# A two-layer decoder step: key products and decay masks of the delta tiles, side-job points, and the loads ahead of each layer

## What was changed

Four things change. (1) `x_prompt` is loaded as four tiles with semaphores of their own, the identity (128 columns of the constants) follows the first tile, and the other constants are issued after the first weight slot. (2) The rows of the convolution taps get a place of their own in `qkv_raw`, so their load for the second layer is issued ahead of that layer's weights; their transposes come after the fourth norm tile instead of before the first. The two buffers of normed rows and one junk output move with them. (3) In a delta tile ScalarE copies qT and bT out. VectorE multiplies each decay matrix by its sign mask before the key products are there, multiplies N and NT by the products first, and then signals TensorE; U, T, aT, and the masked A32 and A64 follow. (4) The side jobs get fixed points, the same in every tile; point 1 is gone.

```diff
--- before.py
+++ after.py
@@ -147,15 +147,14 @@
     return OUT_ORDER.index(t)
 
 
-SIDE_POINTS = tuple(range(11)) + (12, 14)
 NSIDE = 6 + STEPS + 3
+SIDE_AT = [(t, point) for t in range(NP) for point in (0, 2, 3, 4, 5, 6, 8, 10, 12) if t == NP - 1 or point != 4]
+assert len(SIDE_AT) == NSIDE
 
 
 def beside(t, point):
 
-    points = NP * len(SIDE_POINTS)
-    at = len(SIDE_POINTS) * t + SIDE_POINTS.index(point)
-    return [n for n in range(NSIDE) if n * points // NSIDE == at]
+    return [n for n in range(NSIDE) if SIDE_AT[n] == (t, point)]
 
 
 def side_jobs(n):
@@ -192,13 +191,11 @@
                 jobs = side_jobs(n)
                 a.extend(jobs[0])
                 v.extend(jobs[1])
-        a += [("cg", t), ("D", t), ("DT", t)]
-        v += [("qT", t), ("kT", t), ("bT", t)]
+        a += [("cg", t), ("D", t), ("DT", t), ("qT", t), ("bT", t)]
+        v += [("kT", t)]
         if t < NP:
             side(0)
         v += [("AA", t), ("AT0", t), ("AT1", t)]
-        if t < NP:
-            side(1)
         a += [("N2", t)]
         v += [("N2T", t)]
         if t < NP:
@@ -316,7 +313,8 @@
 
 
 
-        hst = [qkv_raw[:, D * (3 + i):D * (3 + i) + D] for i in range(2)]
+        hst = [qkv_raw[:, 2560 + D * i:2560 + D * i + D] for i in range(2)]
+        state_rows = qkv_raw[0:28, 4608:4608 + CCH]
 
         cut = Cut(work)
         XW = 3 + SEQ + 7 * DB
@@ -326,7 +324,7 @@
         taps = cut(NCT * 28).rearrange("p (c n) -> p c n", c=NCT)
         tail = cut(NCT * 27).rearrange("p (c n) -> p c n", c=NCT)
         tail_rows = proj_raw[0:27, NP * PW + BK:NP * PW + BK + CCH]
-        state_rows = proj_raw[0:28, 0:CCH]
+
         zeros = proj_raw[:, 5 * D:6 * D]
         conv_rows = proj_raw[0:NS, CCH:2 * CCH]
         g_final = hst[0]
@@ -385,7 +383,7 @@
         rowsT = [cut(KT * CAP) for _ in range(2)]
         got = [proj_raw[:, D * i:D * i + D] for i in range(2 * NT)]
         w_route = qkv_raw[:, 3840:3840 + KT * 36].rearrange("p (k n) -> p k n", k=KT)
-        junk1, junk2 = qkv_raw[:, 2 * D:3 * D], qkv_raw[:, 2 * D:3 * D]
+        junk1, junk2 = work[:, 0:D], qkv_raw[:, 2 * D:3 * D]
         cut = Cut(qkv_raw)
         hid = [cut(128) for _ in range(2)]
         gate_act = [cut(128) for _ in range(2)]
@@ -425,7 +423,8 @@
             return keep[name]
 
         consts_loaded = lasting("consts_loaded")
-        x_loaded = lasting("x_loaded")
+        ident_loaded = lasting("ident_loaded")
+        x_loaded = [lasting(f"x_loaded{t}") for t in range(NT)]
         zeros_ready = lasting("zeros_ready")
         slot_full = [lasting(f"slot_full{i}") for i in range(4)]
         small_set = lasting("small_set")
@@ -645,10 +644,11 @@
         @block.sync
         def _(sp):
             sp.wait_ge(small_set, 1)
-            sp.dma_start(x[:, 0:NP, :], ins["x_prompt"].rearrange("b (t p) d -> p (b t) d", p=128)).then_inc(x_loaded, 16)
-            sp.dma_start(x[0:NS, NP, :], ins["x_sample"].rearrange("b s d -> (b s) d")).then_inc(x_loaded, 16)
-            sp.dma_start(consts[:, :], c_dram).then_inc(consts_loaded, 16)
-
+            for t in range(NP):
+                sp.dma_start(x[:, t, :], ins["x_prompt"].rearrange("b (t p) d -> t p (b d)", p=128)[t]).then_inc(x_loaded[t], 16)
+                if t == 0:
+                    sp.dma_start(consts[:, 0:128], c_dram[:, 0:128]).then_inc(ident_loaded, 16)
+            sp.dma_start(x[0:NS, NP, :], ins["x_sample"].rearrange("b s d -> (b s) d")).then_inc(x_loaded[NP], 16)
 
             def used_up(n):
                 if n < 3:
@@ -684,7 +684,9 @@
 
             gain_load(0)
             conv_loads(0)
-            for n in range(3):
+            stream(0, 0)
+            sp.dma_start(consts[:, 128:NCONST], c_dram[:, 128:NCONST]).then_inc(consts_loaded, 16)
+            for n in range(1, 3):
                 stream(0, n)
             for L in range(DEPTH):
                 s = of_layer[L]
@@ -762,6 +764,7 @@
                     down_load(e, e)
                 if L + 1 < DEPTH:
                     gain_load(L + 1)
+                    conv_loads(L + 1)
                     for n, e in ((0, NE - 4), (1, NE - 2)):
                         sp.wait_ge(s.act_filled, A0 + 2 * e + 2)
                         stream(L + 1, n)
@@ -776,8 +779,6 @@
                         sp.dma_start(got[2 * t + k][0:ROWS[t], :], y_rows[at:at + 2 * ROWS[t], :].rearrange("(p c) d -> p (c d)", c=2)).then_inc(gathered[2 * t + k], 16)
                 if L + 1 < DEPTH:
                     stream(L + 1, 2)
-                    sp.wait_ge(got_used, L * NT + 1)
-                    conv_loads(L + 1)
             for t in range(NT):
                 sp.wait_ge(fin_row, t + 1)
                 if t < NP:
@@ -858,7 +859,6 @@
                 act.wait_ge(s.root_asked, roots[0])
                 act.activation(ap, ap, ACT.Sqrt).then_inc(s.root_ready, 1)
 
-            act.wait_ge(x_loaded, 32)
 
             def enter(L):
 
@@ -866,6 +866,8 @@
                     if t < NT:
                         if L:
                             act.wait_ge(got_used, (L - 1) * NT + t + 1)
+                        else:
+                            act.wait_ge(x_loaded[t], 16)
                         if L * NT + t:
                             act.wait_ge(row_squared, L * NT + t)
                         act.activation(junk1[0:ROWS[t]], x[0:ROWS[t], t, :], ACT.Square, accum_out=ssq[0:ROWS[t], t:t + 1]).then_inc(row_squared, 1)
@@ -986,12 +988,16 @@
                         bank = get((label, t))
                         act.activation(dst[0:r, 0:CH * w], bank[0:r, 0:CH * w], ACT.Exp).then_inc(s.act_drained, 1)
 
+                    kq = KQ_[:, 0:6 * r].rearrange("p (g m n) -> p g m n", g=3, m=2)
+                    for label, m in (("qT", 1), ("bT", 0)):
+                        bank = get((label, t))
+                        act.activation(kq[:, :, m, :], hd(bank[:, 0:3 * r], 3), ACT.Copy).then_inc(s.act_drained, 1)
+
                     def out(label, dst, n=CW, rr=r):
                         bank = get(label)
                         act.activation(dst[0:rr, 0:n], bank[0:rr, 0:n], ACT.Copy).then_inc(s.act_drained, 1)
                     if t < NP:
                         side(t, 0)
-                        side(t, 1)
                     out(("N2", t), N2_, CH * w)
                     if t < NP:
                         side(t, 2)
@@ -1142,6 +1148,7 @@
                     mm = tr(bank[:, r * gg:r * gg + r], src[:, 128 * gg:128 * gg + 128])
                 mm.then_inc(done, 1)
             side(0)
+            after(("kT", t))
             after(("bT", t))
             kq = KQ_[:, 0:6 * r].rearrange("p (g m n) -> p g m n", g=3, m=2)
 
@@ -1293,18 +1299,12 @@
                 base = HOME[n] * SLOT + at
                 return ring[:, base:base + k * cols].rearrange("p (k n) -> p k n", k=k)
 
-            pe.wait_ge(consts_loaded, 16)
+            pe.wait_ge(ident_loaded, 16)
             for L in range(DEPTH):
                 s = of_layer[L]
                 if L:
                     pe.wait_ge(of_layer[L - 1].act_drained, A0 + 2 * NE)
                     pe.wait_ge(of_layer[L - 1].vec_drained, V0 + 2 * NE)
-                pe.wait_ge(taps_loaded, L * 32 + 32)
-                bank, done = job(("tapsT",))
-                for c in range(NCT):
-                    mm = tr(bank[:, 28 * c:28 * c + 28], state_rows[:, 128 * c:128 * c + 128])
-                mm.then_inc(done, 1)
-
                 for t in range(NT):
                     pe.wait_ge(s.rows_ready, t + 1)
                     r = ROWS[t]
@@ -1313,7 +1313,16 @@
                         for k in range(4):
                             mm = tr(bank[:, k * r:k * r + r], hst[t % 2][0:r, 4 * h + k::KT])
                         mm.then_inc(done, 1)
+                    if t == NT - 2:
+                        pe.wait_ge(taps_loaded, L * 32 + 32)
+                        bank, done = job(("tapsT",))
+                        for c in range(NCT):
+                            mm = tr(bank[:, 28 * c:28 * c + 28], state_rows[:, 128 * c:128 * c + 128])
+                        mm.then_inc(done, 1)
                 after(("norm1", NT - 1, 1))
+                if L == 0:
+                    pe.wait_ge(consts_loaded, 16)
+
                 def sample_rows(bank, w):
 
                     n4 = w.shape[2] // 4
@@ -1783,36 +1792,35 @@
             dve.tensor_tensor(hd(rw_[0:r]), hd(kb_[0:r]), inner(ex_cg[0:r, 0:CH], 64), ALU.mult)
             dve.tensor_tensor(hd(qd_[0:r]), hd(q), inner(ex_cg[0:r, 0:CH], 64), ALU.mult)
             dve.tensor_tensor(hd(kd_[0:r]), hd(k), inner(ex_cg[0:r, CH:2 * CH], 64), ALU.mult).then_inc(s.delta_w, 1)
-            kq = KQ_[:, 0:6 * r].rearrange("p (g m n) -> p g m n", g=3, m=2)
-            bank = get(("qT", t))
-            kept(dve.tensor_copy(kq[:, :, 1, :], hd(bank[:, 0:3 * r], 3)))
             bank = get(("kT", t))
             for hh in range(2):
                 p = slice(64 * hh, 64 * hh + 64)
```

(44 more changed lines are left out.)

## The computation

```python
h = rmsnorm(x, norm1_g)
au, av, bq, bk, bv, cq, ck, cv, cz, cb, ca = split_cols(h @ w_in)
...
qkv, conv_state = short_conv(jnp.concatenate([cq, ck, cv], axis=-1), conv_buf, c_conv_w)
...
decay = jnp.exp(jnp.where(incl, cg[..., :, None] - cg[..., None, :], -jnp.inf))
a_mat = jnp.where(strict, bb[..., :, None] * jnp.einsum('...id,...jd->...ij', kb, kb) * decay, 0.0)
rhs = jnp.concatenate([bb[..., None] * vb, (bb * jnp.exp(cg))[..., None] * kb], axis=-1)
sol = lax.linalg.triangular_solve(a_mat + jnp.eye(chunk, dtype=jnp.float32), rhs,
                                  left_side=True, lower=True, unit_diagonal=True)
...
attn = jnp.einsum('...id,...jd->...ij', qb, kb) * decay
```

## The kernel as it stood

| what | before |
|---|---|
| median of 3 runs | 1839.42 us (1837.28 to 1840.15) |
| profiled execution: its time, its span | 1845.39 us, 1843.6 us |
| PE busy | 1547.8 us, 84% |
| DVE busy | 621.2 us, 34% |
| ACT busy | 382.5 us, 21% |
| mean granted clock | 0.896 |
| DMA | 337.22 MB, mean 183 GB/s |

### One profiled run, no edit

The page is one execution under the profiler, slowest core; times in us unless marked ns, Lnnn a source line. Parts: engine busy times, 40 slices in busy tenths (PEclk is TensorE's granted clock), DMA queues, the critical chain, the costliest instruction groups (busy, mean ns, idle before and its releaser), DMA issues. The chain is left out here.

```text
span 1843.6 us, 31250 instructions
## 1 busy us (share of the span) xinstructions
PE 1547.8 (84%) x12952; PEld 1016.9 (55%) x12952; DVE 621.2 (34%) x1609; ACT 382.5 (21%) x947; POOL 148.1 (8%) x185
## 2 busy tenths in 40 slices
PE   5999978888879799888479999788889797987782
PEld 3466666777545454544244756667765455554451
DVE  2442235674422311111234422366653133111114
ACT  3212132231521111111222120323305111111112
POOL 0000000000000122222100000000000001222210
PEclk9999988896889799999879998789959897999996
DMA  7140120002691599999711401200027835999994
GB/s 289 48 148 2 61 98 2 2 2 81 201 353 66 189 385 392 398 399 398 284 30 47 149 17 45 97 2 2 2 80 241 314 122 211 388 393 395 399 396 189
DMA packets 107115, 337.22 MB, mean 183 GB/s; under 512 B 33660, under 2 KB 57468, under 8 KB 82284
## 3 DMA queue, kind: packets, MB, share of 16 engines
q1 hardware_dynamic: 87708, 305.80, 44.2%
q0 software_dynamic: 12464, 25.92, 4.0%
q10 hardware_dynamic: 6816, 3.67, 0.7%
HBM read 313.25 MB, written 37.80 MB: 190 GB/s over the span
## 5 line engine op out<-in xcount | busy, mean ns | idle before, releaser
L1656 PE MATMUL bank<-ring,proj_raw 128*64 128x256 f32 x1536 | 200.8, 416 | 46.9 <-DMA ring<-in_w 45.1
L1400 PE MATMUL bank<-ring,hT_raw 128*128 128x384 f32 (+2 forms) x768 | 228.0, 460 | 0.0
L1400 PEld LDWEIGHTS bank<-ring,hT_raw 128*128 128x128 f32 x768 | 148.4, 194 | 77.3 <-issue 3.3
L1656 PEld LDWEIGHTS bank<-ring,proj_raw 128*64 128x64 f32 x1536 | 126.9, 144 | 106.1 <-issue 57.6
L2314 DVE TENSOR_TENSOR qkv_raw<-qkv_raw,bank 128x128 f32<-128x128 f32 x64 | 18.4, 287 | 432.5 <-ACT qkv_raw L1070 432.5
L1337 PE MATMUL bank<-hT_raw,ring 128*128 128x512 f32 x288 | 128.9, 601 | 0.0
L1561 PE MATMUL bank<-ring,hT_raw 128*128 128x512 f32 x256 | 113.6, 597 | 0.0
L825 POOL DMA_INDIRECT proj_raw<-h_rows,idx x64 | 61.1, 955 | 647.7 <-DVE idx L1963 378.5
L1116 PE MATMUL bank<-work 64*64 64x64 f32 (+1 forms) x1608 | 66.6, 241 | 37.6 <-DVE work L1813 26.2
L1676 PE MATMUL bank<-ring,proj_raw 128*64 128x512 f32 x384 | 92.9, 604 | 1.3 <-issue 1.3
L1337 PEld LDWEIGHTS bank<-hT_raw,ring 128*128 128x128 f32 x288 | 54.0, 193 | 62.3 <-issue 61.5
(11 more groups left out here) (322 smaller groups left out, 2145.3 us busy)
## 6 DMA issues: line engine op xcount, KB each, us to landing
ring<-in_w SPq DMA_DIRECT2D x144, 1024.0 KB, 23.2
work<-in_w SPq DMA_DIRECT2D x32, 1024.0 KB, 21.4
proj_raw<-in_w SPq DMA_DIRECT2D x16, 1024.0 KB, 29.4
ring<-in_w_in SPq DMA_DIRECT2D x10, 1536.0 KB, 16.9
ring<-in_cache_win_k SPq DMA_DIRECT2D x12, 768.0 KB, 5.5
ring<-in_cache_win_v SPq DMA_DIRECT2D x12, 768.0 KB, 6.5
ring<-in_w_out SPq DMA_DIRECT2D x4, 2048.0 KB, 16.4
proj_raw<-y_rows SPq DMA_DIRECT2D x16, 512.0 KB, 7.2
```

Source lines behind the costliest of these rows:

```text
L1400: mm = pe.matmul(bank[0:ROWS[t], 0:w.shape[2]], hT[:, k, 128 * t:128 * t + ROWS[t]], w[:, k, :], start=k == 0, stop=k == KT - 1)
L1656: mm = pe.matmul(bank[CAP * j:CAP * j + CAP, 0:256].rearrange("p (w f) -> p w f", w=2), rowsT[k % 2][:, CAP * c:CAP * c + CAP], w13[:, :, ...
```

## Measured

Change in run time: -3.7%.

The change made the kernel faster: 1769.0 us against 1839.05 us (medians of 4 runs each, 1766.12 to 1777.54 and 1837.28 to 1840.15). The ratio is 0.9628, with a 95% interval of 0.9591 to 0.9664. It is 70 us less, where 34 were forecast. The profiled execution after took 1777.54 us, the slowest of its four, with a span of 1775.7 us.

The account below looks back on a forecast made before the run. TensorE's waits in the three places changed were taken to be on the path, with later stages shifting along. 1839.4 less 5 (start), 8 (between layers) and 21 (delta tiles) gave 1805 us, range 1795 to 1818.

Parts of the forecast that it names:

- The wait: Delta tile, TensorE idle 3.81 us between key products and squaring: VectorE's 4.9 us there become about 1.4, 3.5 us less.
- the term of the delta tiles: Delta tiles: 2.5 us less in each of eight prompt tiles, 20 us, and about 1 us for the two sample tiles.
- the deferred multiplies: Delta tiles: VectorE's multiplies moved beside N2, N4 and M1, among side jobs, give back perhaps 1 us a tile.
- The copies by ScalarE: Delta tiles: ScalarE's copies let the key products start somewhat sooner; no separate size given.
- The start: Kernel start: x in tiles lets ScalarE's square begin near 6 us, identity ends the constants wait; 5 of some 7 us.
- Between the layers: Before the second layer's projections: TensorE's 7.9 us wait on the tap rows goes with early loading, 8 us.
- The sample tiles: The two sample delta tiles: about 1 us saved in all.
- The way to end slower: Delta tiles: later U updates and ScalarE's copies cost 6 us a prompt tile, first weights late; about 1852 us, chance slower 0.03.

## Review

### Why the prediction was wrong

The direction was right, and the size was short by half: 34 us were forecast, 70 came. The main cause of the 70 us is the earlier signal in the delta tiles, through two effects of similar size. The wait of TensorE between the key products and the first squaring (N2) fell from 3.8 to about 0.4 us in each of eight prompt tiles, and TensorE's clock was at its lower level, 1.2 GHz instead of 2.4, for 37 us of these tiles instead of 92. With the new order of the tiles alone the kernel took 1792.2 us where the kernel before took 1843.0; with the whole change, but the signal given late, it took 1817.7 against 1844.3.

The step that failed is the term of the delta tiles. The prediction took 3.5 us off the wait, gave 1 us back for the deferred multiplies, and summed 2.5 us over eight tiles to 20. The eight tiles gave 52.7 us: TensorE stood idle 28.4 us less in them, and the same 2467 matmuls of each layer's four tiles kept it busy 24.3 us less. The first part was sized nearly right; the second, the clock, was put at nothing.

- **The wait.** It was sized well: 3.4 us less in a tile, 27 us in eight. In six of the eight tiles a side job's products ran within the old wait, so TensorE itself stood idle for 23.1 us of its 30.4; they run in other places now. The tile that was read for the forecast had none of them.
- **The copies by ScalarE.** They were to let the key products start somewhat sooner, and did not: in the tile that was read the key products ended 7.3 us behind the tile's start before, and 7.4 us after.
- **The deferred multiplies.** They gave back less than 1 us. The second layer's third tile ran at full clock in both traces, so it shows the change without the clock: 43.9 us before, 40.8 after, 3.1 us less. From N2 to its end it took 32.8 us before and 33.1 after. The two windows, before and then after:

```profile
1260.50:1304.40 43.90, 37.38 (x629) 31.11 (x629) 30.98 (x88) 12.97 (x36) 0.00 (x0) 1.00 0.01 2
```

```profile
1205.50:1246.30 40.80, 37.23 (x628) 31.10 (x628) 30.12 (x84) 13.60 (x38) 0.00 (x0) 1.00 0.01 2
```

- **The clock.** It had no term at all, and this is the large error. The tile that the prediction read its wait from was the only one of the eight at full clock. The others took 46.3 to 52.8 us. The first layer's third tile, the same work, took 47.7, and the windows of before show the clock falling inside its wait, which lasted from 352.8 to 356.6 us; the next products took 2.83 us instead of 1.61:

```profile
352.00:355.00 3.00, 0.77 (x16) 0.53 (x10) 2.90 (x9) 0.00 (x0) 0.00 (x0) 1.00 0.00 0
355.00:358.00 3.00, 1.42 (x26) 1.42 (x28) 1.49 (x3) 0.00 (x0) 0.00 (x0) 0.50 0.00 0
358.00:361.00 3.00, 3.00 (x36) 2.76 (x32) 0.56 (x1) 1.68 (x4) 0.00 (x0) 0.50 0.02 5
```

```profile
356.58 2.83 PE L1116 MATMUL bank<-work 64*64 64x64 f32 x48 [3.81 <-DVE work L1813]
```

  After the change the eight tiles spent 37 us at 1.2 GHz instead of 92. At 0.40 us for each us at the low level, an estimate from the run with added matmuls (below), this is 22 us. With the 27 of the wait it makes 49 of the 52.7.

  That a filled wait keeps the clock up, without anything else of the change, is shown by the kernel before with six unused matmuls put into the wait: N2 started no sooner, the low-clock time in the tiles fell from 92 to 29 us, and the kernel was 13 us faster (1829.7 us against 1843.0). Its eight tiles took 16.1 us less although N2 came 8 x 1.1 us later, 25 us for 63 us of low clock, which is the 0.40. The Trainium skill, "TensorE: Matmul & The Clock Gate", section "HAM oscillation — how this bites in real kernels", tells of a clock that falls in each repeated wait and makes the next stretch of products slow. The traces here show the same pattern, but not in each wait, as the next point tells. The same page puts the price of low-clock time at half of it; the estimate here is 0.40, perhaps since the tiles also wait for VectorE and ScalarE, which no run tested.

- **Where the clock fell.** In the trace of before only three of the eight waits ahead of N2 held the start of a stretch at 1.2 GHz or were followed by it within 0.8 us, 24 us of the 92 in all. Most of the others began at the opening of a layer's first tile, where TensorE had stood idle for 4.6 us, or behind later waits for VectorE of 2.1 to 2.5 us, and one of these lasted 17 us. With the wait ahead of N2 filled or shortened (the new order alone), these later waits were as long as before, but no stretch behind them lasted more than 3.5 us. Why they became shorter, no run shows. The reverse is clearer: with the whole change, but the signal given late, five of the eight waits ahead of N2 brought a stretch at 1.2 GHz, 41 us in all, where the kernel after has none.
- **The start.** 5 us were forecast and 4.5 came. ScalarE began at 4.98 us, a microsecond sooner than thought, but stood 2.47 us for the second tile of x.
- **Between the layers.** 8 us were forecast. From the last expert matmul to the second layer's first projection product it was 8.6 us less, and 9.5 over the whole stretch from the sample delta tile. With the loads changed alone the kernel gained 12.5 us, against 13 forecast for these two places together. The sample tiles, put at 1 us in all, gave at least 2.5: their waits ahead of N2 fell from 1.55 to 0.30 us each.
- **The way to end slower.** The fear was that the later updates and ScalarE's added copies would cost 6 us a tile. At full clock a tile lost nothing of that kind beyond the 0.3 us between 3.4 and 3.1.

The fixed side-job points, alone, made no difference that can be told (ratio 0.9986, 0.9967 to 1.0006). On top of the new order they seem to matter a little: the eight tiles took 331.0 us with the whole change and 335.1 with the new order alone, at the same busy time of TensorE (298.6 and 298.2 us), so the 4.1 us are idle time. The waits ahead of the state products show it: in a layer's first and fourth tile they were 2.5 us with the new order alone, and 1.72 and 0.9 us with the whole change. No run has the new order and the new points without the loads, and of the 70 us some 7 lie outside what the new order alone (50.8) and the loads alone (12.5) gave.

### What to carry to other kernels

Before pricing a wait of TensorE, look at the granted clock of the stretches around it, tile by tile: where equal tiles differ in length and clock, the wait can cost more than it is long, and the tile that was read may be the cheapest one. Give the consumer its signal as soon as its own operands are ready, and put what only later stages need behind it, even on a busy vector engine. A small load that the matmuls need first belongs ahead of the large streams in the load queue, and needs a place that is free by then. The tap rows, 28 rows, shared a buffer with the gathered expert rows: their load could be issued only at 916.7 us, when VectorE had used the first of these, and behind a weight load of 1.5 MB issued at 911.5 us it landed 11 us later and held TensorE for 7.9 us.

### What the runs showed of the hardware

- Work that nobody uses, put into a wait of 3.8 us that came back eight times, made the kernel 13 us faster (1829.7 us against 1843.0), though it made the next products 1.1 us later on average. The low-clock time in these tiles fell from 92 to 29 us.
- A wait of 3.8 us does not lower the clock every time. The second layer's third tile of the kernel before had it and stayed at 1.00. Shorter ones can lower it: behind a wait of 1.72 us in the kernel after, the second layer's first tile went to 0.50 at 1152.1 us and stayed there for 17 us, though the first layer's first tile, with the same wait, stayed there for 3.4 us.
- The executions of one kernel differ: the ten of the kernel with the fixed points alone spread over 12 us (1831.85 to 1843.84), and the one that was profiled took 7.7 us less than their median.
- A load of x in four tiles let ScalarE begin at 4.98 us, but the second tile was there only at 8.60 us. The identity and tiles two to four had been issued by 3.84 us; why the second tile came 3.6 us behind the first was not tested.
